# Mixer pass of a streaming-encoder trunk: gates first, replicas by 32x32 tiles, pool weights folded into the output projection

## The edit

- Order in a tile: gate and val 0 to 2, replicas 0, gate and val 3, replicas 1, a 0 and 1, replicas 2, a 2 and 3, replicas 3, the convolution, and then the output projection of the tile before, with the conv's sums between its groups. Tile 0 begins with the block of gates.
- A replica matmul reads 32 rows and writes 32 columns (four by four tiles) where it read 128 rows; the shift is the outer loop and the four banks the inner one.
- The pool weights, times pool_scale, are multiplied once into the upper half of the output weights (fold); dbuf, in two buffers, goes straight into the output projection, and the pool projections and their copies are gone.
- ScalarE, and not VectorE, writes the conv's output to hbuf; the sums' zb and z2b have four buffers each. The conv's halos are copied at once and not group by group.
- x and the residual rows share one set of buffers, and even and odd tiles use different sets. Scaling, the cast and one of the centrings of a tile go into the gates of the tile after the next, those of tile 6 into the first FFN tile, whose SiLU for tile 7 moves from group 1 to group 3.
- The transposing load for the first FFN tile is issued sooner, and GpSimd's conversions of the last mixer tile wait until it has landed. ScalarE waits for GpSimd's last product of stage B before the first queries of stage C.

```diff
-    ycat = alloc("ycat", [8, T], BF16)
+    ycat = alloc("ycat", [4, T], BF16)
+    dbuf = [alloc("dbuf%d" % i, [4, T], BF16) for i in range(2)]
     hbuf = alloc("hbuf", [4, T], F32)
-    zb = [alloc("zb%d" % i, [T], BF16) for i in range(2)]
-    z2b = [alloc("z2b%d" % i, [T], BF16) for i in range(2)]
+    zb = [alloc("zb%d" % i, [T], BF16) for i in range(4)]
+    z2b = [alloc("z2b%d" % i, [T], BF16) for i in range(4)]
     mean_sb = alloc("mean_sb", [T], F32)
-    var_sb = alloc("var_sb", [T], F32)
-    rstd_sb = alloc("rstd_sb", [T], F32)
     high = low + 32768
     assert off[0] <= high
     off[0] = high
+    var_sb = alloc("var_sb", [T], F32)
+    rstd_sb = alloc("rstd_sb", [T], F32)
...
+            def gate_val(t, js):
                 x = xb[nxb("A", t) % 2]
-                if t == 0:
...
-                else:
+                if t and js[0] == 0:
                     pe.wait_ge(*xb_cast[t % 2].at(t))
-                    for m in range(4):
...
-                for j in range(4):
+                for j in js:
                     blk = W_GV + j // 2
-                    if t == 0 and j % 2 == 0:
+                    if t == 0 and j == 0:
+                        LA[blk] = acquire(blk)
+                        names = [("gate", t, 0), ("val", t, 0), ("gate", t, 1), ("val", t, 1)]
+                        bs = [open_bank(nm, R6) for nm in names]
+                        for kc in range(8):
+                            if kc % 4 == 0:
+                                pe.wait_ge(*w0_cast[kc // 4].at("w"))
+                                pe.wait_ge(*x0_cast[kc // 4].at("x"))
+                            for m in range(4):
+                                i = pe.matmul(ps[bs[m]], lhsT=slot(0)[:, kc * 512 + m * 128:kc * 512 + m * 128 + 128],
+                                              rhs=x[:, kc, :], start=kc == 0, stop=kc == 7)
+                                if kc == 7:
+                                    i.then_inc(B.full[bs[m]], 1)
+                    if t == 0 and j < 2:
+                        continue
+                    if t == 0 and j == 2:
                         LA[blk] = acquire(blk)
                     feature_group(("gate", t, j), R6, slot(LA[blk]), j % 2 * 256, x)
                     feature_group(("val", t, j), R6, slot(LA[blk]), j % 2 * 256 + 128, x)
-                if t == NT - 1:
-                    release(LA[W_A], ("a", t, 3))
+                    if t == 1:
+                        cstats(0, j)
+                if t == NT - 1 and js[-1] == 3:
                     release(LA[W_GV], ("val", t, 1))
                     release(LA[W_GV + 1], ("val", t, 3))
 
+            def a_groups(t, ms):
+                x = xb[nxb("A", t) % 2]
+                if t == 0 and ms[0] == 0:
+                    LA[W_A] = acquire(W_A)
+                for m in ms:
+                    feature_group(("a", t, m), R6, slot(LA[W_A]), m * 128, x)
+                if t == NT - 1 and ms[-1] == 3:
+                    release(LA[W_A], ("a", t, 3))
+
             def replicate(t, j):
 
-                for q in range(4):
...
-            def wout(t, pool, also=None):
+                pe.wait_ge(*B.emptied(("val", t, j)))
+                bs = [open_bank(("rp", t, j, q), R6) for q in range(4)]
+                for s in range(4):
+                    for q in range(4):
+                        r = slice(32 * q, 32 * q + 32)
+                        i = pe.matmul(ps[bs[q]][32 * s:32 * s + 32, :], lhsT=ident4[r, :], rhs=glu_ext[r, j, 27 + s:539 + s],
+                                      start=True, stop=True, skip_group_check=True, tile_position=(32 * q, 32 * s))
+                        if s == 3:
+                            i.then_inc(B.full[bs[q]], 1)
+
+            def fold():
+
+                for h in range(2):
+                    LA[W_OUT + h] = acquire(W_OUT + h)
+                pe.wait_ge(*pw_dve.at("poolw"))
+                for h in range(2):
+                    for g in range(4):
+                        b = open_bank(("fold", h, g), R6)
+                        pe.matmul(ps[b], lhsT=poolw[:, g * 128:(g + 1) * 128],
+                                  rhs=slot(LA[W_OUT + h])[:, g * 512:g * 512 + 512], start=True,
+                                  stop=True).then_inc(B.full[b], 1)
+
+            def wout(t, pool, stats_of=None):
                 if t == 0:
-                    LA[W_OUT] = acquire(W_OUT)
-                    LA[W_OUT + 1] = acquire(W_OUT + 1)
+                    for h in range(2):
+                        for g in range(4):
+                            pe.wait_ge(*B.emptied(("fold", h, g)))
                 for g in range(4):
-                    pe.wait_ge(*B.emptied(("pw", t, g)))
+                    pe.wait_ge(*mix_pool.at((t, g, "d")))
                 for j in range(4):
                     pe.wait_ge(*ycat_act.at((t, j)))
                 for tb in range(4):
+                    cols = slice(tb * 128, tb * 128 + 128)
                     for h in range(2):
-                        token_group(("A", t, "z", tb, h), pool, ycat, tb, slot(LA[W_OUT + h]))
-                    if also is not None:
-                        replicate(also, tb)
+                        b = open_bank(("A", t, "z", tb, h), pool)
+                        for kc in range(8):
+                            x = dbuf[t % 2][:, kc, cols] if kc < 4 else ycat[:, kc - 4, cols]
+                            i = pe.matmul(ps[b], lhsT=x, rhs=slot(LA[W_OUT + h])[:, kc * 512:kc * 512 + 512], start=kc == 0,
+                                          stop=kc == 7)
+                        i.then_inc(B.full[b], 1)
+                        if stats_of is not None and 2 * tb + h < 4:
+                            cstats(stats_of, 2 * tb + h)
                 if t == NT - 1:
                     release(LA[W_OUT], ("A", t, "z", 3, 0))
                     release(LA[W_OUT + 1], ("A", t, "z", 3, 1))
...
-                    if j:
...
-                              stop=True).then_inc(B.full[b], 1)
 
 
...
-            pe.wait_ge(*c_cast[1].at("ident"))
+            pe.wait_ge(*c4_cast.at("ident4"))
             for t in range(NT):
-                win(t)
+                gate_val(t, (0, 1, 2))
+                replicate(t, 0)
+                gate_val(t, (3,))
+                replicate(t, 1)
+                a_groups(t, (0, 1))
+                replicate(t, 2)
+                a_groups(t, (2, 3))
+                replicate(t, 3)
+                if t == 1:
+                    fold()
+                conv(t)
                 if t:
                     wout(t - 1, R6, t)
-                else:
...
-            cstats(NT - 1, 3)
             for t in range(NT):
                 ffn("B", t)
...
             def conv_silu(t, j):
                 act.wait_ge(*cn_dve.at((t, j, "mul")))
-                act.activation(out=ycat[:, 4 + j, :], in_=hbuf[:, j, :], func=AF.Silu, bias=vcol("conv_ln_b", j),
+                if t:
+                    act.wait_ge(*B.filled(("A", t - 1, "z", 3, 1)))
+                act.activation(out=ycat[:, j, :], in_=hbuf[:, j, :], func=AF.Silu, bias=vcol("conv_ln_b", j),
                                scale=vcol("conv_ln_g", j)).then_inc(*ycat_act.up((t, j)))
 
-            def take_pool(t):
...
-                for m in range(4):
+            def take_fold():
+                for h in range(2):
+                    for g in range(4):
+                        b, n = B.of(("fold", h, g))
+                        act.wait_ge(B.full[b], n + 1)
+                        act.activation(out=ring[3 + h][:, g * 512:g * 512 + 512], in_=ps[b], func=AF.Identity,
+                                       bias=zero[:, :]).then_inc(B.free[b], 1)
+
+            def take_a(t, ms):
+                for m in ms:
                     b, n = B.of(("a", t, m))
                     act.wait_ge(B.full[b], n + 1)
                     if t:
                         act.wait_ge(*mix_pool.at((t - 1, m, "halo")))
                     act.activation(out=a_ext[:, m, 15:527], in_=ps[b], func=AF.Identity, bias=zero[:, :]).then_inc(B.free[b], 1)
-                for j in range(4):
-                    if t and j:
-                        conv_silu(t - 1, j - 1)
-                    b, n = B.of(("gate", t, j))
+
+            def take_copies(t, j):
+                for q in range(4):
+                    b, n = B.of(("rp", t, j, q))
                     act.wait_ge(B.full[b], n + 1)
-                    if j >= 2:
-                        act.wait_ge(*B.emptied(("val", t, j - 2)))
-                    act.activation(out=th[j % 2][:, :], in_=ps[b], func=AF.Tanh, bias=zero[:, :],
-                                   scale=0.5).then_inc(B.free[b], 1)
+                    if t and j == 0 and q == 0:
+                        act.wait_ge(*glu4_dve.at(t - 1))
+                    act.activation(out=glu4[:, j, q, 28:540], in_=ps[b], func=AF.Identity, bias=zero[:, :]).then_inc(B.free[b], 1)
+
+            def gate_tanh(t, j):
```

(164 more changed lines are left out.)

81 lines of the change are left out of this document (22 added, 59 removed).

## The computation

```python
def pool_conv_mixer(x, w_in, pool_w, pool_scale, dw_w, dw_b, cn_g, cn_b, w_out):
    u = x @ w_in                                   # 1024 -> 1536
    a, b_val, b_gate = split(u, 512, axis=-1)
    # A: four groups of 128 channels, trailing windows of 2, 4, 8, 16
    d = stack([trailing_mean(a_g, w) - a_g for g, w in enumerate((2, 4, 8, 16))])
    y_a = einsum('bsgc,gcd->bsgd', d, pool_w).reshape(b, s, 512) * pool_scale
    # B: gated, causal depthwise conv of 31 taps, LayerNorm over 512 channels, SiLU
    glu = b_val * sigmoid(b_gate)
    h = causal_dwconv(glu, dw_w, dw_b)
    y_b = silu(layer_norm(h, cn_g, cn_b))
    return concatenate([y_a, y_b], -1) @ w_out     # 1024 -> 1024

# trunk: mixer, then the gated FFN with a per-layer input, for layer 0;
# attention over a band of 576 keys, then the same kind of FFN, for layer 1
x = layer_norm(alpha * x + mixer(x)); x = layer_norm(alpha * x + ffn(x) + ple(x, p))
```

## The kernel as it stood

| | us |
|---|---|
| measured, median of 3 (range) | 3239.35 (3237.78 to 3272.92) |
| the profiled execution | 3238.7 |
| its span, slowest core (all cores 3225.3 to 3237.1) | 3237.1 |
| TensorE busy in it | 3170.8 |
| VectorE, ScalarE, GpSimd busy | 2166.4, 1432.7, 684.5 |
| chain that ended last | 89% TensorE, 4% VectorE, 2% DMA |

### Its profile

The page is one execution under the profiler, slowest core; times in us unless marked ns, Lnnn a source line. Parts: engine busy times, 40 slices in busy tenths (PEclk is TensorE's granted clock), DMA queues, the critical chain, the costliest instruction groups (busy, mean ns, idle before and its releaser), DMA issues.

```text
span 3237.1 us, 58981 instructions; the slowest of 8 cores (3225.3 to 3237.1 us)
## 1 busy us (share of the span) xinstructions
PE 3170.8 (98%) x18992; PEld 1457.7 (45%) x18992; DVE 2166.4 (67%) x3455; ACT 1432.7 (44%) x2188; POOL 684.5 (21%) x774
## 2 busy tenths in 40 slices
PE   7999999999999999999999999999999999999998
PEld 3444444444444444444455455544444444444443
DVE  4768784856748567474588877888557576485575
ACT  4556552433324334242777777763233242242331
POOL 5655612122021120220000000001121120211212
PEclk9999999999999999999999999999999999999999
DMA  8888898779798997695555555459557366474561
GB/s 154 160 173 179 180 229 258 208 185 237 203 244 216 198 246 222 203 226 174 167 183 168 166 173 182 148 173 311 166 171 218 130 179 182 167 215 132 178 205 62
DMA packets 210378, 612.87 MB, mean 189 GB/s; under 512 B 112144, under 2 KB 112400, under 8 KB 167824
## 3 DMA queue, kind: packets, MB, share of 16 engines
q1 hardware_dynamic: 202608, 541.81, 53.6%
q0 software_dynamic: 7472, 67.29, 15.7%
HBM read 558.88 MB, written 138.94 MB: 216 GB/s over the span
## 4 chain that ended last, share of the span: by engine, by line
PE 89%; DVE 4%; issue 2%; DMA 2%; SPq 1%; ACT 1%; DVEq 0%; POOL 0%; POOLq 0%; ACTq 0%; another core or an unknown queue 0%
PE psb L333 37%; PE psb L499 18%; PE psb L518 12%; PE psb L341 11%; PE psb L432 2%; PE psb L477 2%; PE psb L487 1%; SPq L1456 1%; PE psb L618 1%; PE psb L658 1%; PE psb L613 1%; PE psb L385 1%; PE psb L664 1%; DVE cb L1046 1%; DMA ring<-wsrc 1%
## 5 line engine op out<-in xcount | busy, mean ns | idle before, releaser
L333 PE MATMUL psb<-xb,ring 128*128 128x512 bf16 x6368 | 1382.0, 379 | 7.5 <-DMA ring<-wc 3.5
L333 PEld LDWEIGHTS psb<-xb,ring 128*128 128x128 bf16 x6368 | 622.9, 98 | 761.6 <-issue 13.0
L823 ACT ACTIVATE cb<-psb,zero,vec 128x512 f32<-128x512 f32 x352 | 273.1, 776 | 847.7 <-PE psb L333 845.3
L499 PE MATMUL psb<-ring,gbuf 128*128 128x512 bf16 x2640 | 572.2, 379 | 0.7 <-DVE ple L1111 0.7
L499 PEld LDWEIGHTS psb<-ring,gbuf 128*128 128x128 bf16 x2640 | 258.2, 98 | 312.6 <-issue 1.6
L941 DVE TENSOR_TENSOR R<-R,psb 128x512 f32<-128x512 f32 x128 | 83.2, 678 | 462.5 <-PE psb L499 445.6
L896 ACT ACTIVATE Pt<-psb,zero 128x1024 bf16<-128x1024 f32 (+3 forms) x312 | 329.4, 1078 | 74.6 <-PE psb L618 72.8
L1307 POOL TENSOR_TENSOR rs<-mv,epst 128x1 f32<-128x1 f32 x128 | 38.3, 299 | 1484.2 <-DVE mv L949 1484.2
L815 ACT ACTIVATE ge<-cb,vec 128x512 f32<-128x512 f32 x352 | 253.4, 720 | 222.6 <-DVE cb L1049 222.4
L1338 POOL TENSOR_TENSOR R<-R,alpha_t 128x1024 f32<-128x1024 f32 x64 | 149.5, 2357 | 765.1 <-DMA R<-res 765.1
L1046 DVE SCALAR_TENSOR_TENSOR cb<-psb,vec,cb 128x511 f32<-128x511 f32 x352 | 263.6, 749 | 48.4 <-ACT gh L827 15.2
(11 more groups left out here) (127 smaller groups left out, 3081.1 us busy)
## 6 DMA issues: line engine op xcount, KB each, us to landing
ring<-wc SPq DMA_DIRECT2D x304, 1024.0 KB, 7.0
res<-R SPq DMA_DIRECT2D x96, 512.0 KB, 8.0
R<-res SPq DMA_DIRECT2D x96, 512.0 KB, 11.9
wc<-wsrc POOLq DMA_DIRECT2D x44, 1024.0 KB, 15.5
zrow<-zn SPq DMA_DIRECT2D x96, 256.0 KB, 9.5
ring<-wc SPq DMA_DIRECT2D x32, 768.0 KB, 17.4
X<-xN SPq DMA_DIRECT2D x32, 512.0 KB, 13.9
out<-R SPq DMA_DIRECT2D x31, 512.0 KB, 3.8
```

The source lines that it names most:

```text
L333: i = pe.matmul(ps[b], lhsT=w[:, kc * 512 + col:kc * 512 + col + 128], rhs=src[:, kc, :], start=kc == 0, stop=kc == 7)
L499: i = pe.matmul(ps[bs[tb]], lhsT=gbuf[:, j, tb * 128:tb * 128 + 128], rhs=slot(L)[:, j8 * 512:j8 * 512 + 512], start=j == 0, stop=j == NFF ...
L823: act.activation(out=cb[j % 3][:, :], in_=ps[b], func=AF.Identity, bias=zero[:, :], scale=vcol(dw, 2 * NFF + j)).then_inc(*c_act.up((s, t, ...
```

## Expected

The prediction took TensorE to bound the mixer, by its work or its waits. Pool projections -7.6, replicas -15, waits -8 and VectorE waiting +2 gave -29 us from 3239: 3210 us, range 3192 to 3229.

## On the chip

Change in run time: +0.36%.

| | before | after |
|---|---|---|
| undisturbed executions, us | 3235.5 to 3241.2, and one of 3272.9 | 3249.1 to 3253.4 |
| their median, us | 3237.1 | 3251.9 |
| ratio, with 95% interval | | 1.0036 (1.0019 to 1.0053) |
| profiled execution, us | 3238.7 | 3251.9 |
| span of the slowest core; mean of the eight | 3237.1; 3231.4 | 3250.4; 3242.0 |

Executions in which one die ran at a lower clock are left out on both sides. By the ratio the kernel is 12 us longer, by the medians 15, though TensorE has less to do. How much less, the slowest cores don't show: in the profile of the kernel after, 235 of the 18968 matmul records of that core are missing, so that 3129.8 us is too low. On the six cores whose records are complete in both profiles, TensorE is busy for 3169.0 us in the mean before and for 3144.2 after, 25 us less.

What follows compares the result with a forecast made beforehand.

Steps and rivals of the forecast that it cites:

- 2 us, of waiting for VectorE: First FFN tile: scaling, cast and one centring of tile 6 add at most some 17 us of VectorE, charged 2 us.
- The rival mechanism: Mixer: ScalarE, with hbuf copies and the root waiting for VectorE's variance, delays the next gates some 5 us a tile; 3250 us.
- 7.6 us for the pool projections: Mixer: pool projections removed, 10.1 us over eight tiles, against eight fold matmuls once, about 2.5 us; gain 7.6 us.
- The replicas' term: Mixer: 64 replica matmuls a tile, sixteen small tiles overlapping, fall from 4.35 us to near 2.5; gain 15 us over eight tiles.
- The term for waits: Mixer: the new order removes most waits for ScalarE copies and for issue before the convolution, and shorter ones; gain 8 us.
- TensorE sets the pace: Mixer: TensorE is nearly always at work, about 51.8 us a tile, so only its work or waits can give time back.
- the start stays: Start of the kernel: the wait for the first x, 14.9 us, was to remain.
- the change of ScalarE's work is hidden: Mixer: the VectorE and ScalarE work that moves was to be mostly hidden behind TensorE.
- some 16 us: First 480 us: the sum of TensorE's listed waits, apart from the start.

## Afterwards

### Why the prediction was wrong

The forecast was 3210 us, a gain of 29; the kernel came out 12 us slower by the ratio of the undisturbed executions (3251.9 against 3237.1 us in their medians).

1. **The main cause was not in the sum at all.** The forecast took the mixer to end in TensorE's work and charged only 2 us, of waiting for VectorE, for what lies behind it; a wait for the FFN's first weights it put at nothing, without a reason. In the changed kernel TensorE waits 21 to 32 us on every core (mean 28.9) for the first weight block of the FFN. SyncE requests it behind the x of the last tile, which waits for stores of two tiles earlier to land (that is the price of rows in place): at 379 to 414 us, and it lands at 422 to 432, where the kernel before had it at 374 to 381. With these four requests put ahead of those stores and of that load, and nothing else changed, the wait is gone, the first FFN matmul comes 31.2 us sooner and the kernel takes 3221.4 us, a ratio of 0.9953 to the kernel before. The diff showed the four requests moved behind the load, though the list of what the change does leaves this out. So the step that failed is the one from TensorE's work to the time: a shorter mixer shortens the kernel only if the next stage's weights are there when it ends, and the sum has no term for them. How much of the wait is the late request and how much the slow landing behind other traffic was not separated.

2. **The rival mechanism was the wrong one.** The forecast's way to a slower kernel was ScalarE delaying the gates by 5 us in each tile, 3250 us. The time is nearly that, by chance: in an undisturbed tile of the kernel after, no such wait shows. TensorE waits for ScalarE only in single places: 3.6 us in tile 1 on every core, and 1.8 to 6.0 us once near 335 us on five of them.

3. **A steady tile gained more than forecast.** The sum had 7.6 us for the pool projections, 15 for the replicas and 8 for waits, 31 over eight tiles, 3.8 per tile. On core 1, from one convolution's start to the next, an undisturbed tile ran from 200.58 to 251.22 us before and runs from 228.73 to 274.37 after: 50.6 against 45.6, a gain of 5.0; in the mean of the eight cores the step from tile 4 to tile 5 took 50.7 us before and takes 45.7. The size of the replicas' term was off: forecast 2.5 us a tile, measured 13.9 / 8 = 1.7, a gain of 34.8 - 13.9 = 20.9 us and not 15. The term for waits held only in such a tile: over all eight, TensorE stood 8.6 us in front of the convolution on the slowest core before and 7.2 after. Core 1's two chains (start, us, what), first the kernel before:

```profile
248.34 0.98 PE psb L385 x14
249.32 0.34 PE psb L445
...
249.94 0.47 ACT glu L791
...
250.51 0.70 ACT glu L791
251.22 3.79 PE psb L432 x64
```

and the kernel after, where the replicas are 0.36 us and the convolution follows them after 0.21:

```profile
264.06 1.89 PE psb L333 x8
265.95 0.36 PE psb L395 x16
266.31 3.56 PE psb L333 x16
269.87 0.36 PE psb L395 x16
270.24 3.56 PE psb L333 x16
273.80 0.36 PE psb L395 x16
274.16 0.21 issue
274.37 7.09 PE psb L459 x128
```

The Trainium skill, in "TensorEngine Tiling (Array Packing)", section "Key Properties", says that tiles operate independently; the trace agrees: sixteen small matmuls of 385 ns each keep TensorE busy for only 13.9 / 32 = 0.43 us.

4. **The first two tiles, and on some cores the last one, gave much of it back.** Without the wait for weights the first FFN matmul would come at 427.3 - 28.9 = 398.4 us, 20 us sooner than before (22 with the requests put ahead) and not 31. In tile 1 there is no output projection in front of the convolution any more, only ScalarE's chain: tanh, eight copies, the root with its table load, two of a, the replicas' copies, and eight copies of the folded weights. The stretch from 75 to 92 us on core 1 has TensorE at 11.2 of 17 us and ScalarE at 14.5:

```profile
50.00:56.00 6.00, 1.71 (x26) 0.68 (x19) 0.29 (x1) 3.55 (x7) 4.82 (x9) 0.91 0.97 262
56.00:75.00 19.00, 19.00 (x112) 7.95 (x110) 2.75 (x4) 6.49 (x11) 11.55 (x17) 0.94 0.80 232
75.00:92.00 17.00, 11.21 (x70) 3.79 (x71) 6.92 (x9) 14.48 (x24) 9.75 (x9) 0.90 0.09 18
```

Ahead of it, from 50 to 56 us, TensorE waits for the x of tile 1, 4.0 to 6.5 us on the cores, where it waited 1.1 at most: it now asks at 50.4 to 51.6 us for data that land at 55.0 to 56.3, only some 3 us sooner than before (56.9 to 59.4). And between the convolutions of tiles 6 and 7 the cores took 46.0 to 54.4 us, 50.2 in the mean, where the tile from 4 to 5 took 45.7. None of this was in the sum, and none was tried by itself.

5. **The first FFN tile lost more than the 2 us charged for it, mostly to a store that lands late.** It can be seen where the weights come in time: with the four requests put ahead of the stores and the load, the eight cores take 3214.7 - 396.1 = 2818.6 us in the mean from the first FFN matmul to the end, against 3231.4 - 418.4 = 2813.0 before, 5.6 us more. TensorE's waits for VectorE's gated products there, which the kernel before doesn't have, are 5.1 us in the mean. VectorE is late with them mainly because a cast that the change moved there waits for a store of tile 5's rows to land (4.5 us in the mean), and in this order the stores stand behind the weights. How much the moved work costs by its length was not measured by itself. So even with the weights in time the mean span shrinks by 22.3 - 5.6 = 16.7 us and not by 29.

6. **What held:** TensorE sets the pace in a steady tile of the mixer, the start stays (14.3 us for the first x), and the change of ScalarE's work is hidden in a steady tile. One reading was loose, and nothing hangs on it: TensorE's waits before 480 us, "some 16 us" apart from the start, are the sum of the whole view; the rows shown with the forecast hold 11.4 us of them.

### What to carry to other kernels

When a stage gets shorter, look at what the next stage needs at its start, and find in the issuing engine's program everything that stands in front of those requests: a queue that waits for a store to land holds back all that is behind it, however early its own data are ready, and what is requested late also lands behind the traffic of the others. Buffers shared between a load and an old tile's stores put such a wait into the queue. And a saving on the busiest engine pays only if its neighbours let go of the banks in time: with nothing changed but replicas 20 us cheaper the kernel took 3236.4 us in the median, no gain that can be told; with the whole change a steady tile gained 5 us.

### What the runs showed of the hardware

- A stop of TensorE costs more than its length. In the 29 us of waiting the granted clock fell from 1.00 to 0.50, that is from 2.4 to 1.2 GHz, and the first 28 matmuls behind it took 7.56 us, where 16 take 3.56 at the full clock (28 of them 6.2).
- Short stops do the same: with small replicas alone put into the kernel before, waits of up to about a microsecond, several in one tile (TensorE busy for 2.37 of 4 us), came before a stretch at a granted clock of 0.70, and 1024 unchanged matmuls took 12.4 us more on the slowest core.
- A 1 MB weight load took 45 us while rows, x and conversions were in flight, against a median of 6.9 over the run; requested at 379 to 383 us it took 43 to 47 us, at 398 us 29, and at 405 to 414 us 15 to 18. The Trainium skill, in "DMA: Bandwidth & Descriptors", section "Anatomy of one DMA — SWDGE (gpsimd) path", says that DMA engines don't wait on semaphores and that any such wait happens on the issuing sequencer. The trace agrees for SyncE: on the slowest core the last load of x, and all that stands behind it, was requested only from 382.96 us on, when the store that it waited for had landed (at 382.9).
